# Streaming encoder layer: from the fourth prompt tile on, 128x128 transposes move from TensorE to transposing DMAs

### What is the reference?

```
def layer(x, ...):                       # x: (B, L, 1024)
    h = rms_norm(x, pre_mix_w)
    p = h @ w_in                         # 1024 -> 3584: q, k, v, g, B, C, hc
    q = rotary(q); k = rotary(k) * RET_DK ** -0.5
    o, s_new = retention_chunkwise(q, k, v, s_ret)   # 4 heads of 128
    o = rms_norm(o, ret_norm_w) * silu(g)
    yc = bg * causal_dwconv(cg * hc, conv_w)
    x = x + rms_norm(concat([o, yc]) @ w_out, post_mix_w)
    h2 = rms_norm(x, pre_ffn_w)
    u = causal_dwconv(h2 @ w_up, ffn_conv_w)         # 1024 -> 4096
    f = (gelu(u) * (h2 @ w_gate)) @ w_down
    return x + rms_norm(f, post_ffn_w)
```

### What does the change do?

For t > 3, `norm` and `tr_to` issue a transposing DMA from ScalarE's queue straight from the row tile to its turned place in SBUF. The TensorE transposes and the copies out of `pT` are left out there. The scheduler's model is given 1.25 us of ScalarE for each issue, and a landing 8 us plus bytes over 150e3 per us behind it.

```
+C_TR_LAT = 8.0
+TR_RATE = 150e3
...
+            if o["dma_key"] is not None and o["dma_key"][0] == "tr":
+                free[e] = st + o["cost"]
+                dma_t = max(dma_t, st) + o["nbytes"] / DMA_RATE
+                done[i] = st + o["cost"] + C_TR_LAT + o["nbytes"] / TR_RATE
+            elif o["dma_key"] is not None:
...
+    def dma_tr(out, in_, reads, writes, nbytes):
+        P.add("act", lambda e: e.dma_start_transpose(out=out, in_=in_), reads, writes, cost=1.25, dma_key=("tr", writes[0]), nbytes=nbytes)
...
     def norm(tl, s, second=False):
...
+        if tl["t"] > 3:
+            dma_tr(tl["hT"][:, :, s * 128:s * 128 + m], hb[:m, hbi, :], [("hb", hbi)], [tl["hk"][s]], 262144)
+            return
         op("pe", [lambda e, k=k: e.transpose(out=pT[:, k * 128: k * 128 + m], in_=hb[:m, hbi, k * 128:(k + 1) * 128], identity=ident[:m, :m]) for k in range(8)],
...
-    def tr_to(src_of, rsrc, dst, wk, m):
+    def tr_to(t, rows, rsrc, dst, wk, m):
+        if t > 3:
+            dma_tr(dst, rows, rsrc, [wk], 131072)
+            return
...
-                tr_to(lambda h: kd[:m, s, h * 128:(h + 1) * 128], [("kte", p, s)], B["kT"][:, :, cols], ("kT", p, s), m)
+                tr_to(tl["t"], kd[:m, s, :], [("kte", p, s)], B["kT"][:, :, cols], ("kT", p, s), m)
...
-                tr_to(lambda h: qrot[:m, rb, h * 128:(h + 1) * 128], [RQ0, RQ1], B["qT"][:, :, cols], ("qT", p, s), m)
+                tr_to(tl["t"], qrot[:m, rb, :], [RQ0, RQ1], B["qT"][:, :, cols], ("qT", p, s), m)
...
-        tr_to(lambda h: ret_b[:m, rbi, h * 128:(h + 1) * 128], [("ret_b", rbi, h) for h in range(H)], qT_[:, :, cols], ("qT", p, s), m)
+        tr_to(t, ret_b[:m, rbi, :], [("ret_b", rbi, h) for h in range(H)], qT_[:, :, cols], ("qT", p, s), m)
```

More of the change, by code:

```diff
@@ L159, in order @@
             cand[e].remove(i)
-            if o["dma_key"] is not None:
+            if o["dma_key"] is not None and o["dma_key"][0] == "tr":
[3 more added lines that the diff above has]
+            elif o["dma_key"] is not None:
                 free[e] = st + C_DMA_ISSUE
@@ L643, in post @@
         op(en, lambda e: e.tensor_tensor(out=x_sb[:m, xs_, :], in0=x_sb[:m, xs_, :], in1=out_ap, op=ALU.add), out_res + [("x", xs_)], [("x", xs_)], co)
-    def tr_to(src_of, rsrc, dst, wk, m):
-        op("pe", [lambda e, h=h: e.transpose(out=pT[:, h * 128: h * 128 + m], in_=src_of(h), identity=ident[:m, :m]) for h in range(H)],
+    def tr_to(t, rows, rsrc, dst, wk, m):
+        if t > 3:
+            dma_tr(dst, rows, rsrc, [wk], 131072)
+            return
+        op("pe", [lambda e, h=h: e.transpose(out=pT[:, h * 128: h * 128 + m], in_=rows[:, h * 128:(h + 1) * 128], identity=ident[:m, :m]) for h in range(H)],
            rsrc + [("ident",)], [("pT",)], 4 * C_TR)
```

### What did one profiled run look like?

The page is one execution under the profiler, slowest core; times in us unless marked ns, Lnnn a source line. Parts: engine busy times, 40 slices in busy tenths (PEclk is TensorE's granted clock), DMA queues, the critical chain, the costliest instruction groups (busy, mean ns, idle before and its releaser), DMA issues.

```text
span 2087.4 us, 29360 instructions; the slowest of 8 cores (2063.4 to 2087.4 us)
## 1 busy us (share of the span) xinstructions
PE 1981.6 (95%) x10630; PEld 937.6 (45%) x10630; DVE 1316.1 (63%) x2454; ACT 924.6 (44%) x1792; POOL 476.0 (23%) x1031
## 2 busy tenths in 40 slices
PE   3996989999999999999999999999999999999997
PEld 1452444444454444444444444444444444444443
DVE  5664876777766746568356665567366674567445
ACT  4464656335344445434444445334444344344323
POOL 3524310011242232212221132112321142111000
PEclk9997999999999999999999999999999999999999
DMA  8547468797544734445434553445335463435432
GB/s 259 173 143 237 151 197 254 234 289 245 205 161 166 255 130 147 164 164 204 164 128 145 190 198 132 162 164 220 146 112 181 138 227 137 164 119 192 141 130 104
DMA packets 109520, 368.95 MB, mean 177 GB/s; under 512 B 8904, under 2 KB 43552, under 8 KB 97216
## 3 DMA queue, kind: packets, MB, share of 16 engines
q1 hardware_dynamic: 109376, 367.08, 51.9%
HBM read 313.43 MB, written 53.62 MB: 176 GB/s over the span
## 4 chain that ended last, share of the span: by engine, by line
PE 82%; DMA 6%; DVE 5%; ACT 3%; issue 1%; SPq 1%; POOL 1%; POOLq 0%; DVEq 0%; ACTq 0%
PE pF L890 34%; PE pF L949 19%; PE pM L701 9%; PE pM L740 7%; PE pM L838 4%; DMA stg<-w_up 2%; PE pF L701 2%; PE pM L890 1%; PE pT L623 1%; PE pF L740 1%; PE pF L838 1%; SPq L375 1%; PE pT L646 1%; DMA kte<-w_gate 1%; PE pM L949 1%
## 5 line engine op out<-in xcount | busy, mean ns | idle before, releaser
L890 PE MATMUL pF<-hT,wug 128*128 128x512 bf16 x3840 | 865.3, 381 | 19.4 <-DVE wug L580 13.4
L890 PEld LDWEIGHTS pF<-hT,wug 128*128 128x128 bf16 x3840 | 372.2, 98 | 459.6 <-issue 15.3
L949 PE MATMUL pF<-wdn,act 128*128 128x512 bf16 x1840 | 420.8, 380 | 7.3 <-DVE act L901 5.5
L893 ACT ACTIVATE up_sb<-pF 128x512 f32<-128x512 f32 x240 | 142.7, 595 | 380.1 <-PE pF L890 375.6
L949 PEld LDWEIGHTS pF<-wdn,act 128*128 128x128 bf16 x1840 | 178.3, 98 | 222.0 <-issue 9.6
L896 DVE SCALAR_TENSOR_TENSOR acc<-up_sb,cvec,acc 128x512 f32<-128x512 f32 x256 | 191.1, 747 | 134.1 <-ACT acc L895 132.6
L901 DVE TENSOR_TENSOR act<-pF,gl 128x512 bf16<-128x512 f32 x229 | 157.8, 689 | 135.3 <-ACT gl L900 117.0
L894 POOL COPY halo_f<-up_sb 128x2 f32<-128x2 f32 x256 | 70.1, 274 | 660.5 <-ACT up_sb L893 659.9
L900 ACT ACTIVATE gl<-acc 128x512 bf16<-128x512 f32 x256 | 160.0, 626 | 129.1 <-DVE acc L898 128.3
L701 PE MATMUL pM<-slab,hT 128*128 128x512 bf16 x880 | 206.2, 383 | 5.4 <-ACT slab L575 3.8
L898 DVE SCALAR_TENSOR_TENSOR acc<-up_sb,cvec,acc 128x512 f32<-128x512 f32 x256 | 198.5, 776 | 4.8
(11 more groups left out here) (327 smaller groups left out, 2200.4 us busy)
## 6 DMA issues: line engine op xcount, KB each, us to landing
wug<-wug_s SPq DMA_DIRECT2D x208, 512.0 KB, 4.2
wdn<-wdn_s SPq DMA_DIRECT2D x28, 2048.0 KB, 8.4
slab<-slab_s SPq DMA_DIRECT2D x54, 1024.0 KB, 5.6
x_sb<-xp SPq DMA_DIRECT2D x32, 512.0 KB, 7.5
stg<-w_up SPq DMA_DIRECT2D x32, 512.0 KB, 7.1
wug_s<-wug SPq DMA_DIRECT2D x32, 512.0 KB, 8.3
yp<-x_sb SPq DMA_DIRECT2D x32, 512.0 KB, 8.4
slab_s<-slab SPq DMA_DIRECT2D x9, 1024.0 KB, 10.4
```

The source lines that it names most:

```text
L890: op("pe", [lambda e, k=k, u=u, pp=pp: e.matmul(pp[:, :nt], lhsT=wug[:, sl, u, k, :], rhs=hT[:, k, :nt], start=(k == 0), stop=(k == 7)) fo ...
L893: op("act", lambda e: e.activation(out=upv[:, 2:2 + nt], in_=PU[:, :nt], func=AF.Copy), [RU, RUP], [RUP], c_act(nt))
L949: op("pe", [lambda e, q=q, hs=hs, m=m, cols=cols, pd=pd: e.matmul(pd[:m, :], lhsT=al[q][0][:, cols], rhs=wdn[:, cs_[q] % 8, hs], start=(q ...
```

### How long did it take before?

| what | value |
|---|---|
| time, median of 3 runs | 2086.89 us (2086.01 to 2100.22) |
| the profiled execution: its own time, its span | 2089.24 us, 2087.4 us |
| spans of the 8 cores | 2063.4 to 2087.4 us |
| TensorE busy | 1981.6 us (95%) |
| VectorE, ScalarE, GpSimd busy | 1316.1, 924.6, 476.0 us |
| share of the chain that ended last: PE, DMA, DVE, ACT | 82%, 6%, 5%, 3% |
| waits of TensorE with a named cause, 900 us to the end | 6.8 us |
| median time from issue to landing, loads of 512 KB from DRAM | 4.2 us (`wug`), 7.5 us (`x_sb`) |

### What happened to the run time?

New time over old: 1.0238, so slower.

The changed kernel took 2142.14 us (median of 4 runs, 2136.24 to 2291.49) against 2088.24 us (4 runs, 2086.01 to 2100.22): 1.0238 times as long, with a 95% interval of 1.0190 to 1.0287. Runs in which the cores of one die ran at a lower clock, as in the longest one here, are in no ratio of this document. The prediction was 2058 us in a range of 2048 to 2084 us, and faster; the kernel became slower.

A forecast was written before the change was run, and what follows sets the result against it. The prediction took TensorE to bound the kernel from the fourth tile on: 2087 us, less 31 us for 560 removed transposes, plus 2 us of new waits, gave 2058 us, with a range of 2048 to 2084 us.

The forecast's parts named there:

- What leaves TensorE's list leaves the time, as long as no new wait comes in: From the fourth tile on TensorE bounds the kernel, busy 236.38 of 237.00 us, so work removed from it shortens the time.
- The saving, 560 x 0.055 us = 31 us: Five tiles of four slabs lose 560 TensorE transposes, 0.055 us each as they overlap: 31 us, all on the path.
- q, k, the retention output and the second norm ... a landing of about 10 us should hide: Many matmul groups lie between these transposes and their first use, so landings of about 10 us should cause no wait.
- The first norm of a tile is the tightest; I allow 1 to 2 us for it and for ScalarE's later evacuations, 2 us in sum.: New waits at a tile's first norm and from ScalarE's later evacuations out of PSUM were to add 2 us in all.
- The mean share of 46% over a tile: DMA engines' busy share in one tile's stretch before the change, cited beside VectorE's 146 us and ScalarE's 104 us.
- The rival named for the other side: Serial, late transposing DMAs or held-up weight loads stall TensorE 15 us per tile: 2131 us; over 1% slower had 0.14.

### Why was the prediction wrong?

**Main cause.** The first norm of each tile was turned by DMAs that are issued just when the old tile's results, the new tile's rows, 2 MB of `wdn` and weights for the feed-forward share the DMA engines. After 900 us the first two of the four in each tile landed 10.6 to 19.7 us after issue on the slowest core, where 2.8 us is the quiet case and the order had been laid out for about 11 us. TensorE, in its fixed order, stood before the first projection matmuls, 24.4 us in all in the same stretch. With only these 20 DMAs the kernel took 2130.11 us against 2092.05 us, 1.84% more, although it has 160 transposes fewer; with all the other 80 DMAs and not these it took 2086.88 us, 0.4% less than before. That it is the crowd of other transfers which delays these landings is read from the traces; no run moved the other transfers away.

**"What leaves TensorE's list leaves the time, as long as no new wait comes in": right.** With the order kept and each DMA replaced by a one-column copy, the kernel took 2056.54 us against 2091.29 us before.

**The saving, 560 x 0.055 us = 31 us: right.** It measured 35 us with the DMAs left out, and 15 us for the 240 transposes of q, k and the retention output, where the same sum gives 13 us.

**"q, k, the retention output and the second norm ... a landing of about 10 us should hide": right for the first three.** Turned alone by DMA they gave 2079.42 us against 2093.93 us, 0.9927 times the time before (0.9910 to 0.9944), a small gain. With the second norm by DMA too, the ratio was 0.9959 (0.9931 to 0.9987): its further 160 transposes brought nothing that was kept. The second norm's rows were late and nobody waited for them (24.9 us in the changed kernel, the longest of its slowest core), but weight loads beside them were late too: with the second norm, q, k and the retention output by DMA, the slowest core waited 20.7 us for the weights `wug` after 900 us, and one load of them took 24.7 us.

**The step that failed: "The first norm of a tile is the tightest; I allow 1 to 2 us for it and for ScalarE's later evacuations, 2 us in sum."** The place was right and the size was not. The first norm alone cost 38 us of time and 9 us of saving that did not show, 47 us in all. The prediction reckoned with one landing time of about 10 us, and the median of both norms was indeed 8.1 us; but the landing was no fixed duration: while the first norm's DMAs were under way, the DMA engines of the changed kernel were full (share 1.18 in 10 us) and moved 176 GB/s, where the kernel before moved 420 GB/s in its full moment. That moment stood in the trace of before, at the start of a tile. The mean share of 46% over a tile, which the prediction cited, hid it.

**The DMAs' own load on the DMA engines was not in the sum.** Issued with nobody waiting for their data, they made the kernel 25 us longer than without them (2081.65 against 2056.54 us). The Trainium skill says in "Advanced Engine Details and Errata", section "X-Bar Transpose (TRN2)", that transposing DMAs are as fast as regular ones. The runs differ here: plain copies of the same bytes in the same 256-byte pieces took 3.8% of the engines' span against 6.2%, and the kernel with them took 2109.46 us against 2142.14 us. The Trainium skill says in "DMA: Bandwidth & Descriptors", section "Issuing engines are not separate DMA queues", that DMAs of ScalarE and SyncE run on the same 16 engines; the trace agrees: behind ScalarE's transposing DMAs one of SyncE's weight loads of 512 KB took 15.7 us, where after 900 us none took over 10.6 us in the kernel before.

**The rival named for the other side came nearest.** It said that transposing DMAs run one after the other and land far later than the order expects, or hold up the weight loads behind them, 15 us per tile, 2131 us. Both the late landings and the held-up loads were there, and 86 us over five tiles are 17 us per tile; whether the DMAs ran one after the other was not tried. A time over 1% slower had been given a chance of 0.14.

**The sum of the loss.** Between 2056.54 us without the DMAs and 2142.14 us with them lie 86 us. About 25 us came with the DMAs even when nobody waited for their data (2081.65 us); on the slowest core there most of it was one weight load of 24.62 us. The rest, some 60 us, came once the engines waited for the turned rows. With plain copies of the same bytes in place of transposing DMAs 53 of the 86 us stayed. Two things were ruled out. ScalarE's wait until a row buffer has been read is not the cost: with four buffers in place of two the kernel took 2146.25 us. And the scheduler's expected landing is not mended by a larger one: with 24 us in place of 8 us it took 2196.08 us. How far the wait for the first norm and the held-up weight loads feed each other was not tried apart: the first norm alone (47 us) and all the others (22 us of saving, 5 us kept, so 17 us) make 64 of the 86 us, and the other 22 us came only with both.

### What carries over to other kernels?

Where a DMA takes over an engine's work, reckon with its longest landing and not with its median: look up what else is issued in the same 20 us, and move only what is needed much later. Here q, k and the retention output could go, the rows that the very next matmuls read could not, and the second norm's rows brought nothing: nobody waited for them, but weight loads beside them came late. Before a transfer is put on the path, read the DMA share in windows of 10 us where it will be issued, not over the stage.

### What did the runs show of the hardware?

- A transposing DMA of 128 x 1024 bf16 from SBUF to SBUF landed in 2.8 us at best and in 24.9 us at worst on the slowest core, 27.9 us on another. Its issue took ScalarE's queue 1.23 us at the median and 4.13 us at most after 900 us on the slowest core; a plain one of the same size took 0.60 us. Around the issue of 4.13 us ScalarE stood idle for 3.33 us.
- 4 transposing DMAs issued within 7 us beside weight loads went with a DMA share of 1.38 in a window of 10 us, while only 111 GB/s moved, and a load of 1 MB took 24.62 us.
- A stall of TensorE of some 8.8 us was followed by 8 matmuls in 3.59 us instead of 1.73 us. The granted clock was 0.76 in the window of the stall and 0.73 in the next, and 1.00 again in the one after.
